# The last two expert pairs reach their tokens by mask products, and the end is summed in PSUM

## The chip, the cores and the metric

The kernel runs on one core of a Trainium2 chip. The metric is the device time in microseconds (us) of one execution. Before the change three runs gave 1459.68, 1459.9 and 1463.1 us, median 1459.9.

The core has five instruction queues: TensorE (PE; its weight loads are shown as PEld), VectorE (DVE), ScalarE (ACT), GpSimd (POOL) and SyncE (SP, which only issues transfers here). Each runs its own program in order; they meet at semaphores. Sixteen DMA engines move data between HBM and the on-chip memory SBUF. Matrix products land in PSUM, eight banks, here two tensors of four banks each, `psv` and `pss`.

## The reference

Two blocks over 512 tokens of width 1024, all in fp32. The change is in the last stage of the second block, a mixture of 32 experts, and in the norm behind it:

```
weights = gp * ew                       # two experts per token, ids eid
acc = sum over e of ((silu(t @ wi[e]_a) * (t @ wi[e]_u)) @ wo[e]) * gate[e, token]
x   = x + gt_m * acc
out = x * rsqrt(mean(x * x) + eps) * final_norm_g
```

## The kernel before

**Experts by pairs.** The 32 experts are done as 16 pairs (`NP = 16`). Per round each expert takes up to 64 tokens (`CAP`), so a pair fills 128 rows; further rounds follow only where an expert has more tokens than that, and with these inputs the trace shows one round. For pair n, buffer k = n % 2:

- GpSimd gathers the pair's 128 token rows from HBM (`gather`), and TensorE turns them (`turn_pair`), VectorE scales them into `xe`.
- TensorE multiplies by the first weights (`first`, L1569, into `pss`), ScalarE takes the silu (L2343), VectorE the product of the two halves (L3380), TensorE turns the result (`turned_hid`, L1579), ScalarE copies it to SBUF (L2347), TensorE multiplies by the second weights (`second`, L1588, into `psv`).
- VectorE scales by the output gate into `yb` (`gated`, L2675), and GpSimd scatters the 128 rows of `yb` to `y_dram` in HBM (`result`, L2583): row `token` for a token's first expert, row `512 + token` for its second. One scatter waits for the one before it.

Weights arrive through SP's queue, 6 MB a pair, into a ring of three.

**The last pair takes another way.** Pair 15 is not scattered. Early on, GpSimd builds a `mask` (L2623 to L2627): for each tile of 128 tokens a 128 x 128 matrix that holds, for token and slot, the token's weight where that slot of pair 15 belongs to it, and 0 elsewhere. TensorE turns it (L1666) just ahead of pair 15's first product, ScalarE copies it to `mask_t` (L2363), and behind the loop one product of `mask_t` with `yb` per tile (L1680, two column halves of 512) gives each token what pair 15 contributes to it.

**The end.** SP reads back, per tile of 128 tokens, the rows `x3` (L1875) and the two rows of `y_dram` per token into `ygat` (L1887), as soon as pair 14's scatter has landed (L1882), tiles in the order 1, 2, 0, 3. For tiles 1, 2 and 3 VectorE adds the two weighted rows to `x3` (`weighted`, L3431), then the mask product from PSUM (`add_last`, L2678). Tile 0 is "folded": ScalarE scales its two rows (L2385) and TensorE adds them and `x3` to the mask product in PSUM by products with the identity (L1689). Then for each tile: squares and their sum and a root on ScalarE (`root_of`, L2378, L2379), a reciprocal and one scaling on VectorE (`scaled`, L3444, L3445), and the output transfer (L1891).

The order is written out by hand for each engine; no planner takes part.

Of the kernel before, what the change touches and what calls it, by code (L numbers as in the profile page):

```python
# [11 lines left out]
ALU = mybir.AluOpType  # L12
# [259 lines left out]
def build(nc, a, out, dumps):  # L272
    ctx = ExitStack()
    with ctx:
# [25 lines left out]
        cols = sb("cols", V_N)  # L300
        ccols = sb("ccols", CONV_K * 24)
        csilu = sb("csilu", KC, 32)
        mod = sb("mod", 48, 2)
# [7 lines left out]
        dn_rt = small[:, 192:256].rearrange("p (a q h) -> p a q h", a=2, q=NT)  # L311
        gb = sb("gb", NT, 32)
        gain = sb("gain", 3 * KC)
        gpar = sb("gpar", 3, 16)
        arow = sb("arow", 2, WC)
# [244 lines left out]
        rkept = at(14 * K, NT, 2, CAP)  # L560
        mask_t = at(14 * K, NT, P)
        mask = arow.rearrange("p a n -> p (a n)").rearrange("p (t x n) -> p t x n", t=NT, x=2)
        last_wt = picked.rearrange("p t n -> p (t n)")[:, 0:4 * NT].rearrange("p (t k x) -> p t k x", t=NT, k=2)
        last_in = picked.rearrange("p t n -> p (t n)")[:, 4 * NT:6 * NT].rearrange("p (t k) -> p t k", k=2)
        READ = (1, 2, 0, 3)
        END = (1, 2, 0, 3)
        FOLDED = (0,)
        MASKED = (1, 2, 3, 0)

        def end_banks(t):  # L570
            return (psv, psv, pss, pss)[t][:, 2 * (t % 2):2 * (t % 2) + 2, :]

# [281 lines left out]
        def _(pe):  # L854
# [729 lines left out]
            def second_half(banks_, k, n, before):  # L1584
                for c0, o in zip((0, 512), banks_):
# [6 lines left out]
                    m.then_inc(s["full_v"], 1)  # L1592

            assert jobs["s"] % 4 == S_MOE, jobs["s"]
            v0, s0 = jobs["v"], jobs["s"]
            rounds = rounds_of(pe)
            with pe.Fori(0, rounds) as r:
# [62 lines left out]
                second(NP - 3, None)  # L1660
                first(NP - 2, "wout_used")
                turned_hid(NP - 2, "win_used")
                second(NP - 2, None)
                pe.wait_ge(s["table_ready"], NT + 1)
                for t in range(NT):
                    m = tr(pss[:, s0 % 4, t * P:(t + 1) * P], mask[:, t, :, :].rearrange("p x n -> p (x n)"), ident)  # L1666
                    if t == 0:
                        m.then_inc(s["wout_used"], 1)
                m.then_inc(s["mask_turned"], 1)
# [5 lines left out]
            pe.wait_ge(s["mask_kept"], rounds)  # L1675
            pe.wait_ge(s["yb_ready"], rounds * NP)
            for t in MASKED:
                o = end_banks(t)
                for c in range(2):
                    m = mm(o[:, c, :], mask_t[:, t, :], yb[:, 1, c * 512:(c + 1) * 512], start=True,  # L1680
                           stop=t not in FOLDED)
                if t in FOLDED:
                    for n, rows_ in enumerate((x3[:, t, :], ygat[:, 0, t, :], ygat[:, 1, t, :])):
                        if n:
                            pe.wait_ge(s["x3_raw"], NT + n)
                        else:
                            pe.wait_ge(s["ld_tile", t], 96)
                        for c in range(2):
                            m = mm(o[:, c, :], ident, rows_[:, c * 512:(c + 1) * 512], start=False, stop=(n == 2))  # L1689
                m.then_inc(s["last_ready"], 1)  # L1690

        @block.sync
        def _(sp):
# [183 lines left out]
            load(rowf, a["final_norm_g_2"].rearrange("(a n) -> a n", a=1).partition_broadcast(P), "ld_rowf")  # L1877
            for t in READ[:2]:
# [4 lines left out]
            for t in READ:  # L1883
                if t in READ[2:]:
# [12 lines left out]
        def _(act):  # L1897
# [451 lines left out]

            raised = {s["sil_ready"]: NP, s["hidT_ready"]: NP, s["free_s"]: NP, s["chain_s"]: 2 * NP, s["mask_kept"]: 1}  # L2350
            followed = {s["full_s"]: 2 * NP, s["sil_used"]: NP, s["mask_turned"]: 1}
            rounds = rounds_of(act)
            with act.Fori(0, rounds) as r:
                L.enter(r, raised, followed)
                silu_of(0, 0)
                for n in range(NP - 3):
                    silu_of((n + 1) % 2, 2 * n + 1)
                    hid_turned(n % 2, 2 * n + 2)
                hid_turned(1, 2 * NP - 5)
                silu_of(0, 2 * NP - 4)  # L2360
                hid_turned(0, 2 * NP - 3)
                L.need(s["mask_turned"])
                L.did(A(mask_t.rearrange("p t n -> p (t n)"), pss[:, q0 % 4, :], ACT.Copy), s["mask_kept"])  # L2363
                silu_of(1, 2 * NP - 2)
                hid_turned(1, 2 * NP - 1)
                L.leave(0)
# [3 lines left out]
            def root_of(n):  # L2370
                t = END[n]
                if t in FOLDED:
                    act.wait_ge(s["last_ready"], MASKED.index(t) + 1)
                    x = end_banks(t).rearrange("p c n -> p (c n)")
                else:
                    act.wait_ge(s["x3_ready"], NT + n + 1 - sum(u in FOLDED for u in END[:n]))
                    x = x3[:, t, :]
                L.did(A(ygat[:, 0, t, :], x, ACT.Square, accum_out=ss[:, t:t + 1]), s["sq_ready"])  # L2378
                L.did(A(ss[:, t:t + 1], ss[:, t:t + 1], ACT.Sqrt, bias=eps, scale=1.0 / DM), s["rs_out"])  # L2379

            root_of(0)
            for t in FOLDED:
                act.wait_ge(s["ld_tile", t], 96)
                for k in range(2):
                    ins = A(ygat[:, k, t, :], ygat[:, k, t, :], ACT.Copy, scale=ewt[:, t, k:k + 1])  # L2385
                    L.did(ins, s["sq_ready"], [s["x3_raw"]])
            for n in range(1, NT):
                root_of(n)

        @block.gpsimd  # L2390
        def _(pool):
# [224 lines left out]
            L.did(TT(last_in, last_in, ewt, ALU.mult))  # L2616
            L.did(TT(last_wt, pick[:, :, :, NE - 2:NE], last_in.unsqueeze(3).broadcast_to([P, NT, 2, 2]), ALU.mult))

# [3 lines left out]

            L.did(TT(mask, rkept[:, :, 0, :].unsqueeze(2).broadcast_to([P, NT, 2, CAP]), per_slot_of(0, 0, 2), ALU.mult))  # L2623
            for x in range(2):
                part = rkept[:, :, 0, :]
                L.did(TT(part, rkept[:, :, 1, :], per_slot_of(1, x, 1)[:, :, 0, :], ALU.mult))
                L.did(TT(mask[:, :, x, :], mask[:, :, x, :], part, ALU.add), s["table_ready"] if x else None)  # L2627
            last = last_of(pool)
# [9 lines left out]
            with pool.Fori(0, last) as i:  # L2638
                for k in range(2):
# [4 lines left out]
                    result(i, k)  # L2644
            result(last, 0)
            for k in range(2):
                pool.wait_ge(s[f"xg_k{k}"], last * 16 + 32)
                pool.wait_ge(s[f"st_y{k}"], last * 16 + (32 - 16 * k))

        @block.vector  # L2650
        def _(dve):
# [775 lines left out]
            def weighted(n):  # L3427
                t = END[n]
                dve.wait_ge(s["ld_tile", t], 96)  # L3429
                for k in range(2):  # L3430
                    L.did(V.scalar_tensor_tensor(x3[:, t, :], ygat[:, k, t, :], ewt[:, t, k:k + 1], x3[:, t, :],  # L3431
                                                 ALU.mult, ALU.add))

            def add_last(n):
                t = END[n]
                dve.wait_ge(s["last_ready"], MASKED.index(t) + 1)
                add(x3[:, t, :], x3[:, t, :], end_banks(t).rearrange("p c n -> p (c n)"), s["x3_ready"])

            def scaled(n):
                t = END[n]  # L3440
                x = end_banks(t).rearrange("p c n -> p (c n)") if t in FOLDED else x3[:, t, :]
# [3 lines left out]
                L.did(V.scalar_tensor_tensor(x3[:, t, :], x, r, rowf, ALU.mult, ALU.mult), s["out_ready"])  # L3445
# [30 lines left out]
```

## Time and profile before

| | |
|---|---|
| median of three runs | 1459.9 us |
| profiled execution, its own time | 1459.99 us |
| its span | 1457.9 us |
| TensorE busy | 1384.6 us, 95% of the span |
| VectorE, ScalarE, GpSimd busy | 49%, 27%, 29% |
| mean granted TensorE clock | 0.98 |

The span runs from the first to the last instruction; the 2.09 us between it and the profiled execution's time lie outside. The shares of busy time are averages over stages with different limits, so they say little on the last 30 us, which the change is about. These are read from the chain of waits (what released what, back from the last instruction), from each engine's timeline and from the transfers' times from issue to landing. Times are counted from the start of the span. One product of 128x512 appears as two records of TensorE.

### The profile page before, as it was taken

What the parts mean: (1) busy time and instruction counts of PE and PEld (TensorE: products, weight loads), DVE (VectorE), ACT (ScalarE), POOL (GpSimd) and SP (SyncE); (2) the same over time, 40 slices, a digit from 0 to 9 for tenths busy, and PEclk for the clock granted to TensorE, in tenths of its full rate; (3) what the DMA queues carried; (4) which work ended last, traced back from release to release, by engine and by line L of the source; (5) the groups of instructions that cost most, each with busy time, mean ns of one, the idle gap of its engine ahead of it and who ended that gap; (6) DMA issues with size and microseconds to landing.
All of it is one profiled execution on the core that took longest, in us unless ns stands there. A gap on an engine that the chain in (4) does not pass through costs nothing. (4 is left out here: it accounts for less than half of the span.)

```text
span 1457.9 us, 21812 instructions
## 1 busy us (share of the span) xinstructions
PE 1384.6 (95%) x8394; PEld 951.9 (65%) x8394; DVE 714.0 (49%) x1256; ACT 390.9 (27%) x799; POOL 428.1 (29%) x321
## 2 busy tenths in 40 slices
PE   7998999999999999998999999999999989998786
PEld 5864555886554447887888877878877874332232
DVE  5260572123438997779543334461355454332225
ACT  3312564102443233432220012330264020000002
POOL 3411020730003716656273635134201003211110
PEclk9999999999999999999999999999999999999999
DMA  8226210122111123331614220231323878999996
GB/s 326 82 97 262 114 59 29 58 87 116 59 59 58 61 84 117 118 118 59 245 58 177 87 116 2 115 76 68 135 63 134 329 259 319 417 419 420 422 413 254
DMA packets 48438, 236.57 MB, mean 162 GB/s; under 512 B 12135, under 2 KB 13423, under 8 KB 27600
## 3 DMA queue, kind: packets, MB, share of 16 engines
q1 hardware_dynamic: 42720, 224.54, 39.6%
q0 software_dynamic: 5040, 8.27, 1.6%
q10 hardware_dynamic: 576, 2.36, 0.4%
q8 instruction: 68, 1.11, 0.3%
q14 instruction: 34, 0.28, 0.1%
HBM read 223.72 MB, written 21.51 MB: 168 GB/s over the span
## 5 line engine op out<-in xcount | busy, mean ns | idle before, releaser
L926 PE MATMUL psv<-arena 128*128 128x256 f32 x1648 | 361.1, 379 | 0.0
L926 PEld LDWEIGHTS psv<-arena 128*128 128x128 f32 x1648 | 313.0, 190 | 43.3 <-issue 1.0
L2678 DVE TENSOR_TENSOR arena<-arena,psv 128x512 f32<-128x512 f32 (+1 forms) x99 | 68.6, 693 | 275.9 <-PE psv L926 273.7
L888 PE MATMUL psv<-arena,wslot 128*128 128x512 f32 x384 | 170.7, 598 | 0.0
L1569 PE MATMUL pss<-arena 128*64 128x512 f32 x432 | 122.1, 635 | 14.9 <-DMA arena<-w_expert_in 14.2
L888 PEld LDWEIGHTS psv<-arena,wslot 128*128 128x128 f32 x384 | 71.2, 190 | 83.2 <-issue 82.8
L888 PE MATMUL pss<-arena 128*128 128x512 f32 (+1 forms) x256 | 106.2, 568 | 1.4 <-ACT arena L2046 1.4
L2910 DVE SCALAR_TENSOR_TENSOR arena<-psv,ccols,arena 128x510 f32<-128x510 f32 (+1 forms) x96 | 71.9, 749 | 50.1 <-ACT arena L2102 46.7
L926 PE MATMUL psv<-arena,wslot 128*128 128x256 f32 x384 | 86.3, 380 | 2.3 <-DVE arena L2678 1.3
L1569 PEld LDWEIGHTS pss<-arena 128*64 128x64 f32 x432 | 38.2, 145 | 70.3 <-issue 70.1
L1912 ACT ACTIVATE arena<-pss 128x512 f32<-128x512 f32 (+2 forms) x89 | 51.5, 578 | 114.2 <-PE pss L888 57.4
L926 PE MATMUL psv<-wslot,arena 128*128 128x256 f32 x320 | 76.5, 396 | 5.6 <-ACT arena L1971 2.5
L888 PEld LDWEIGHTS pss<-arena 128*128 128x128 f32 x256 | 47.7, 190 | 51.6 <-issue 48.4
L926 PEld LDWEIGHTS psv<-arena,wslot 128*128 128x128 f32 x384 | 72.6, 190 | 13.2 <-issue 2.3
L2456 POOL TENSOR_TENSOR arena<-wslot 128x1024 f32<-128x1024 f32 x11 | 26.4, 2396 | 178.4 <-PE pss L1076 91.9
L926 PEld LDWEIGHTS psv<-wslot,arena 128*128 128x128 f32 x320 | 63.0, 199 | 16.7 <-ACT arena L1971 3.7
L2474 POOL TENSOR_TENSOR arena<-arena 128x1024 f32<-128x1024 f32 x20 | 49.1, 2453 | 81.0 <-DVE arena L2771 35.8
L3380 DVE TENSOR_TENSOR arena<-pss,arena 128x256 f32<-128x256 f32 x16 | 6.8, 424 | 129.6 <-ACTq L240 129.6
L2675 DVE TENSOR_TENSOR arena<-arena 128x512 f32<-128x512 f32 (+2 forms) x64 | 50.5, 789 | 32.8 <-ACT arena L2058 22.3
L1588 PE MATMUL psv<-arena 128*64 128x512 f32 x236 | 54.8, 598 | 2.9 <-ACTq L240 1.6
L2343 ACT ACTIVATE arena<-pss 128x256 f32<-128x256 f32 x16 | 6.1, 384 | 185.0 <-PE pss L1569 185.0
L2456 POOL TENSOR_TENSOR arena<-arena 128x1024 f32<-128x1024 f32 x10 | 23.8, 2384 | 101.3 <-PE psv L926 101.2
(420 smaller groups left out, 2071.4 us busy)
## 6 DMA issues: line engine op xcount, KB each, us to landing
wslot<-w_blocks SPq DMA_DIRECT2D x56, 1024.0 KB, 5.0
arena<-w_blocks SPq DMA_DIRECT2D x30, 1024.0 KB, 6.0
arena<-w_expert_out SPq DMA_DIRECT2D x29, 1024.0 KB, 24.6
arena<-w_expert_in SPq DMA_DIRECT2D x28, 1024.0 KB, 26.6
arena<-w_expert_in SPq DMA_DIRECT2D x28, 512.0 KB, 8.4
arena<-w_expert_in SPq DMA_DIRECT2D x6, 2048.0 KB, 24.8
y_dram<-arow SPq DMA_DIRECT2D x1, 4096.0 KB
arena<-c_pool SPq DMA_DIRECT2D x4, 1024.0 KB, 9.1
```

Source lines behind the costliest of these rows:

```text
L888: m = mm(o, l, r, start=(n == 0), stop=(n == len(pairs) - 1))
L926: m = mm(o[:, j * HALF_T:(j + 1) * HALF_T], l[:, c, j * P:(j + 1) * P], r[:, c, :], start=new and j == 0 and c == 0, stop=j == 1 and c == ...
L1569: m = mm(o[x * CAP:(x + 1) * CAP, :], xe[:, k, c, x * CAP:(x + 1) * CAP], win[2 * w + x][:, c, :], start=(c == 0), stop=(c == KC - 1))
L1588: m = mm(o[x * CAP:(x + 1) * CAP, :], hidT[:, k, c, x * CAP:(x + 1) * CAP], wout_home(n, x, c)[:, c0:c0 + 512], start=(c == 0), stop=(c == 1))
L1912: L.did(A(dst, src, func, **kw), s[sig] if sig else None, [s["free_s"]])
L2343: L.did(A(sil[:, k, :], pss[:, (q0 + job) % 4, 0:DE], ACT.Silu), None, [s["sil_ready"]])
L2456: L.did(TT(part[0], a21, a22, ALU.add), s["part_ready"])
L2474: L.did(TT(term[n], lo, hi, ALU.subtract), s["term_ready"])
L2675: L.did(V.tensor_tensor(o, x, y, ALU.mult), *sig)
L2678: L.did(V.tensor_tensor(o, x, y, ALU.add), *sig)
L2910: L.did(V.scalar_tensor_tensor(o[:, lo:hi], b[:, lo + m:hi + m], tap(j, k), o[:, lo:hi], ALU.mult, ALU.add), s["conv_ready"] if k == 4 els ...
L3380: L.did(V.tensor_tensor(hid[:, k, :], pss[:, (s0 + job) % 4, DE:2 * DE], sil[:, k, :], ALU.mult), s["hid_ready"], [s["free_s"], s["sil_use ...
```

## The change

Pairs 14 and 15 both go by masks; nothing of either is scattered.

- GpSimd builds two masks instead of one. The second lies where early tensors of the program lay, which are put together in one tensor `early_kit` for it.
- TensorE turns both masks (8 transposes instead of 4) behind pair 14's first product, into the two PSUM banks that pair 15 will use next; ScalarE copies both out.
- `of_pair(k, t, ...)` is the product of mask k with `yb[k]` for tile t. For two tiles (`EARLY`) the product of pair 14 stands inside pair 15's work, one on either side of `turned_hid(15)`.
- SP's readback waits for the scatter of pair 13 (L1882 before).
- All four tiles are now summed in PSUM: `x3` enters by identity products (`rows_as_they_are`) for each tile, after VectorE has added the weighted rows to it; for one tile (`SCALED`, tile 0) ScalarE scales the rows and they enter by identity products too. The tiles' order is 0, 2, 3, 1. VectorE's `add_last` is gone, and norm and scaling read PSUM.

```diff
-        MASKED = (1, 2, 3, 0)
+        END = (0, 2, 3, 1)
+        SCALED = END[0]
+        EARLY = (0, 2)
...
+            def of_pair(k, t, start, stop):
+                o = end_banks(t)
+                for c in range(2):
+                    m = mm(o[:, c, :], mask_t[k][:, t, :], yb[:, k, c * 512:(c + 1) * 512], start=start, stop=stop)
+                return m
+            def rows_as_they_are(t, rows_, stop):
+                o = end_banks(t)
+                for c in range(2):
+                    m = mm(o[:, c, :], ident, rows_[:, c * 512:(c + 1) * 512], start=False, stop=stop)
+                return m
...
                 first(NP - 2, "wout_used")
+                pe.wait_ge(s["table_ready"], NT + 1)
+                for k in range(2):
+                    for t in range(NT):
+                        m = tr(pss[:, (s0 + 2 + k) % 4, t * P:(t + 1) * P],
+                               masks[k][:, t, :, :].rearrange("p x n -> p (x n)"), ident)
+                m.then_inc(s["mask_turned"], 1)
                 turned_hid(NP - 2, "win_used")
                 second(NP - 2, None)
-                (4 transposes of the one mask)
-                first(NP - 1, None)
+                pe.wait_ge(s["mask_kept"], r + 1)
+                first(NP - 1, "wout_used")
+                pe.wait_ge(s["yb_ready"], r * NP + (NP - 1))
+                of_pair(0, EARLY[0], True, False)
                 turned_hid(NP - 1, "win_used")
+                of_pair(0, EARLY[1], True, False)
                 second(NP - 1, None)
                 pe.drain().then_inc(s["wout_used"], 1)
-            (L1676 to L1690: per tile one mask product, and for tile 0 three identity products)
+            t = SCALED
+            pe.wait_ge(s["ld_tile", t], 96)
+            rows_as_they_are(t, x3[:, t, :], False)
+            for k in range(2):
+                pe.wait_ge(s["x3_raw"], NT + 1 + k)
+                rows_as_they_are(t, ygat[:, k, t, :], False)
             pe.wait_ge(s["yb_ready"], rounds * NP)
+            of_pair(1, t, False, True).then_inc(s["last_ready"], 1)
+            for n, t in enumerate(END[1:]):
+                if t not in EARLY:
+                    of_pair(0, t, True, False)
+                of_pair(1, t, False, False)
+                pe.wait_ge(s["x3_ready"], NT + 1 + n)
+                rows_as_they_are(t, x3[:, t, :], True).then_inc(s["last_ready"], 1)
...
-                sp.wait_ge(s[f"st_y{k}"], rounds * (NP // 2 * 16) + 16 * (1 - k))
+                sp.wait_ge(s[f"st_y{k}"], rounds * (NP // 2 * 16))
...
-            result(last, 0)
...
-            weighted(0)
-            add_last(0)
             weighted(1)
-            add_last(1)
+            weighted(2)
             dve.wait_ge(s["ld_rowf"], 16)
             scaled(0)
             weighted(3)
-            add_last(3)
             for n in range(1, NT):
                 scaled(n)
```

TensorE's program inside the loop, from pair 15's first product to its second (`pss<-arena 64x512` is the first product, `psv<-arena 64x512` the second, the rows of 128x128 the turning of the hidden rows). Before:

```order
L1569 MATMUL pss<-arena 64x512 x8
L1622 REGISTER_ALU
L1569 MATMUL pss<-arena 64x512 x8
L1639 REGISTER_ALU
L1609 REGISTER_ALU
L1579 MATMUL pss<-const,arena 128x128 x2
L1603 REGISTER_ALU x2
L1588 MATMUL psv<-arena 64x512 x8
```

And now:

```order
L1576 MATMUL pss<-arena 64x512 x8
L1642 REGISTER_ALU
L1576 MATMUL pss<-arena 64x512 x8
L1604 MATMUL psv<-arena 128x512 x2
L1659 REGISTER_ALU
L1629 REGISTER_ALU
L1586 MATMUL pss<-const,arena 128x128 x2
L1604 MATMUL pss<-arena 128x512 x2
L1623 REGISTER_ALU x2
L1595 MATMUL psv<-arena 64x512 x8
```

Two products of pair 14's mask, of two column halves each (L1604), have come in, one ahead of the turning and one behind it.

TensorE's program from the loop's end to its own (the rows of 128x512 are mask products, where they name `const` identity products). Before:

```order
L1597 COMPARE_AND_BRANCH
L1676 REGISTER_ALU
L1680 MATMUL psv<-arena 128x512 x2
L1680 MATMUL pss<-arena 128x512 x4
L1680 MATMUL psv<-arena 128x512 x2
L1689 MATMUL psv<-arena,const 128x512 x6
```

And now:

```order
L1617 COMPARE_AND_BRANCH
L1610 MATMUL psv<-arena,const 128x512 x6
L1705 REGISTER_ALU
L1604 MATMUL psv<-arena 128x512 x2
L1604 MATMUL pss<-arena 128x512 x2
L1610 MATMUL pss<-arena,const 128x512 x2
L1604 MATMUL pss<-arena 128x512 x4
L1610 MATMUL pss<-arena,const 128x512 x2
L1604 MATMUL psv<-arena 128x512 x4
L1610 MATMUL psv<-arena,const 128x512 x2
```

Fourteen column halves have become 24, and the identity products of tile 0, which stood last, stand first.

## Rows read from the trace of the kernel before

**Rows 1.** Chain of waits, its last part: start, duration, what.

```profile
1423.66 6.46 DMA y_dram<-arena
...
1434.74 11.70 DMA arena<-y_dram
...
1453.54 1.28 DVE arena L3445
```

**Rows 2.** Timeline of TensorE, 1400 to 1458: start, duration, instruction, records, idle before.

```profile
1416.90 0.50 PE L1579 MATMUL pss<-const,arena 128*128 128x128 f32 x2 [1.14 <-DVEq L240]
1418.19 3.65 PE L1588 MATMUL psv<-arena 128*64 128x512 f32 x16 [0.79 <-ACTq L240]
1421.77 0.66 PE L1666 MATMUL pss<-const,arow 128*128 128x128 f32 x4
1422.36 7.09 PE L1569 MATMUL pss<-arena 128*64 128x512 f32 x32
1430.59 0.50 PE L1579 MATMUL pss<-const,arena 128*128 128x128 f32 x2 [1.14 <-DVEq L240]
1431.88 3.65 PE L1588 MATMUL psv<-arena 128*64 128x512 f32 x16 [0.79 <-ACTq L240]
1436.38 1.98 PE L1680 MATMUL psv<-arena 128*128 128x512 f32 x4 [0.85 <-DVEq L240]
...
1443.35 5.32 PE L1689 MATMUL psv<-arena,const 128*128 128x512 f32 x12
```

**Rows 3.** Timeline: pair 13's scatter, and SP's x3 issues.

```profile
1410.92 1.01 POOL L2583 DMA_INDIRECT y_dram<-arena  x1 [7.17 <-POOLq L2635]
...
1417.69 0.91 SPq L1875 DMA_DIRECT2D arena<-x_dram  x2
```

**Rows 4.** Transfers by issue: that scatter, second x3, last weights, first readback; size, us to landing.

```profile
y_dram<-arena POOLq DMA_INDIRECT x1, 8.1
...
arena<-x_dram SPq DMA_DIRECT2D x1, 512.0 KB, 14.0
...
arena<-w_expert_out SPq DMA_DIRECT2D x1, 1024.0 KB, 30.0
...
arena<-y_dram SPq DMA_DIRECT2D x1, 512.0 KB, 3.8
```

**Rows 5.** A stretch: PE, PEld, DVE, ACT, POOL busy, PEclk, DMA share, GB/s.

```profile
1428.00:1430.00 2.00, 1.45 (x8) 0.28 (x4) 0.00 (x0) 0.38 (x1) 0.00 (x0) 1.00 0.17 70
```

**Rows 6.** Timeline of GpSimd, where it builds the mask, to its next gather.

```profile
1222.39 1.05 POOL L2623 TENSOR_TENSOR arow<-arena 128x512 f32<-128x512 f32 x1
1223.52 0.62 POOL L2626 TENSOR_TENSOR arena<-arena 128x256 f32<-128x256 f32 x1
...
1225.02 0.62 POOL L2626 TENSOR_TENSOR arena<-arena 128x256 f32<-128x256 f32 x1
...
1229.71 0.18 POOL L2589 COPY arena<-arena 128x1 uint32 x1 [3.27 <-DVEq L240]
```

**Rows 7.** Timeline of ScalarE and VectorE at the end.

```profile
1422.47 0.60 ACT L2363 ACTIVATE arena<-pss 128x512 f32<-128x512 f32 x1 [4.65 <-PE pss L1666]
...
1436.61 2.60 DVE L3431 SCALAR_TENSOR_TENSOR arena<-arena 128x1024 f32<-128x1024 f32 x2 [0.34 <-DVE arena L2675]
...
1442.74 2.42 ACT L2385 ACTIVATE arena<-arena 128x1024 f32<-128x1024 f32 x2 [0.70 <-DMA arena<-y_dram]
...
1448.77 1.02 ACT L2378 ACTIVATE arena<-psv 128x1024 f32<-128x1024 f32 x1 [2.03 <-PE psv L1689]
...
1449.92 0.29 ACT L2379 ACTIVATE small<-small,const 128x1 f32<-128x1 f32 x1
...
1453.34 0.16 DVE L3444 RECIPROCAL small<-small 128x1 f32<-128x1 f32 x1
```

**Rows 8.** Timeline of weight loads (PEld) in the identity products, first and last.

```profile
1443.35 0.19 PEld L1689 LDWEIGHTS psv<-arena,const 128*128 128x128 f32 x1 [0.24 <-issue]
...
1447.65 0.19 PEld L1689 LDWEIGHTS psv<-arena,const 128*128 128x128 f32 x1 [0.24 <-issue]
```

More of the change, by code:

```diff
@@ L300, in build @@
         cols = sb("cols", V_N)
-        ccols = sb("ccols", CONV_K * 24)
-        csilu = sb("csilu", KC, 32)
+        early_kit = sb("early_kit", CONV_K * 24 + KC * 32 + NT * 32 + 3 * 16)
+        ccols = early_kit[:, 0:CONV_K * 24]
+        kit_at = CONV_K * 24
+        csilu = early_kit[:, kit_at:kit_at + KC * 32].rearrange("p (c n) -> p c n", n=32)
+        kit_at += KC * 32
+        gb = early_kit[:, kit_at:kit_at + NT * 32].rearrange("p (t n) -> p t n", n=32)
+        kit_at += NT * 32
+        gpar = early_kit[:, kit_at:kit_at + 3 * 16].rearrange("p (a n) -> p a n", n=16)
         mod = sb("mod", 48, 2)
@@ L560, in build, with by_bank @@
         rkept = at(14 * K, NT, 2, CAP)
[L561 to L567, printed above, removed]
-        MASKED = (1, 2, 3, 0)
+        mask_t = [at(24 * K, NT, P), at(14 * K, NT, P)]
+        masks = [early_kit[:, 0:2 * NT * CAP].rearrange("p (t x n) -> p t x n", t=NT, x=2),
+                 arow.rearrange("p a n -> p (a n)").rearrange("p (t x n) -> p t x n", t=NT, x=2)]
+        last_wt = picked.rearrange("p t n -> p (t n)")[:, 0:8 * NT].rearrange("p (t k x) -> p t k x", t=NT, k=2)
+        last_in = picked.rearrange("p t n -> p (t n)")[:, 8 * NT:10 * NT].rearrange("p (t k) -> p t k", k=2)
+        END = (0, 2, 3, 1)
+        SCALED = END[0]
+        EARLY = (0, 2)
         def end_banks(t):
-            return (psv, psv, pss, pss)[t][:, 2 * (t % 2):2 * (t % 2) + 2, :]
+            return (psv[:, 1:3, :], psv[:, 0:4:3, :], pss[:, 0:2, :], pss[:, 2:4, :])[t]
+        def by_bank(row):
+            return row.rearrange("p (c n) -> p c n", c=2)
         def scratch(name, *shape):
@@ L1877, in _ @@
             load(rowf, a["final_norm_g_2"].rearrange("(a n) -> a n", a=1).partition_broadcast(P), "ld_rowf")
[L1878 removed]
+            for t in END[:2]:
                 x3_again(t)
             for k in range(2):
[L1882 to L1884 removed]
+                sp.wait_ge(s[f"st_y{k}"], rounds * (NP // 2 * 16))
+            for t in END:
+                if t in END[2:]:
                     x3_again(t)
@@ L2362, in _ @@
                 L.need(s["mask_turned"])
-                L.did(A(mask_t.rearrange("p t n -> p (t n)"), pss[:, q0 % 4, :], ACT.Copy), s["mask_kept"])
+                for k in range(2):
+                    L.did(A(mask_t[k].rearrange("p t n -> p (t n)"), pss[:, (q0 + 2 + k) % 4, :], ACT.Copy),
+                          s["mask_kept"] if k else None)
                 silu_of(1, 2 * NP - 2)
@@ L2371, in root_of @@
                 t = END[n]
[L2372 to L2378, printed above, removed]
-                L.did(A(ss[:, t:t + 1], ss[:, t:t + 1], ACT.Sqrt, bias=eps, scale=1.0 / DM), s["rs_out"])
[L2381 to L2387, printed above, removed]
+                act.wait_ge(s["last_ready"], n + 1)
+                L.did(A(by_bank(ygat[:, 0, t, :]), end_banks(t), ACT.Square, accum_out=ss[:, t:t + 1]), s["sq_ready"])
+                L.did(A(ss[:, t:t + 1], ss[:, t:t + 1], ACT.Sqrt, bias=eps, scale=1.0 / DM), s["rs_out"])
+            t = SCALED
+            act.wait_ge(s["ld_tile", t], 96)
+            for k in range(2):
+                ins = A(ygat[:, k, t, :], ygat[:, k, t, :], ACT.Copy, scale=ewt[:, t, k:k + 1])
+                L.did(ins, s["sq_ready"], [s["x3_raw"]])
+            for n in range(NT):
                 root_of(n)
@@ L2616, in _ @@
             L.did(TT(last_in, last_in, ewt, ALU.mult))
-            L.did(TT(last_wt, pick[:, :, :, NE - 2:NE], last_in.unsqueeze(3).broadcast_to([P, NT, 2, 2]), ALU.mult))
+            L.did(TT(last_wt, pick[:, :, :, NE - 4:NE], last_in.unsqueeze(3).broadcast_to([P, NT, 2, 4]), ALU.mult))
             def per_slot_of(k, x, n):
                 return last_wt[:, :, k, x:x + n].unsqueeze(3).broadcast_to([P, NT, n, CAP])
[L2623 to L2627, printed above, removed]
+            for k in range(2):
+                L.did(TT(masks[k], rkept[:, :, 0, :].unsqueeze(2).broadcast_to([P, NT, 2, CAP]),
+                         per_slot_of(0, 2 * k, 2), ALU.mult))
+            for k in range(2):
+                for x in range(2):
+                    part = rkept[:, :, 0, :]
+                    L.did(TT(part, rkept[:, :, 1, :], per_slot_of(1, 2 * k + x, 1)[:, :, 0, :], ALU.mult))
+                    L.did(TT(masks[k][:, :, x, :], masks[k][:, :, x, :], part, ALU.add),
+                          s["table_ready"] if k == x == 1 else None)
             last = last_of(pool)
@@ L2644, in _ @@
                     result(i, k)
-            result(last, 0)
             for k in range(2):
                 pool.wait_ge(s[f"xg_k{k}"], last * 16 + 32)
-                pool.wait_ge(s[f"st_y{k}"], last * 16 + (32 - 16 * k))
+                pool.wait_ge(s[f"st_y{k}"], last * 16 + 16)
         @block.vector
```

36 lines of the change are left out of this document (5 added, 31 removed).

## The prediction

> **What bounds the kernel now.** I read the chain of waits first, because only its last links can move the end. Its last 34 us are one story [rows 1]: the scatter of pair 14 (6.46 us until its rows lie in y_dram), then the readback of y_dram queued behind it, whose last transfer is issued at 1434.74 and needs 11.70 us, then VectorE. So a transfer, not an engine, sets the end, and the obvious reading is: let the readback start earlier and the end comes earlier. Next I read TensorE's timeline of the same stretch [rows 2]. TensorE is in order and idles there in four small gaps: 1.14 us before pair 14's transposes, 1.14 and 0.79 us around pair 15's, 0.85 us before the mask products of the end. After 1443.35 + 5.32 = 1448.67 it has nothing more to do, 9 us before the span ends. So it has slack, and the question is how much of it the change spends.
>
> **The change, part by part.** All starts from the profiled execution: span 1457.9, own time 1459.99, hence 2.09 us outside the span; its time is 0.1 us above the median of 1459.9.
>
> *The scatter of pair 14 goes, and the readback waits for pair 13's instead.* Pair 13's scatter is issued at 1410.92 and lands 8.1 us later, 1419.0 [rows 3, 4]; pair 14's landed at 1423.66 + 6.46 = 1430.12 [rows 1]. So SP may issue the readback 11.1 us earlier. Not all of that is transfer time won: of the two early x3 tiles, issued 0.46 us apart from 1417.69, the second needs 14.0 us, because the last weights, which took up to 30.0 us, are still in the same queue [rows 3, 4]. It lands at about 1432.2, although the 16 DMA engines are on average only 0.17 busy from 1428 to 1430 [rows 5]: a few of them are behind, a transfer has landed only when its slowest part has, and the y rows queue behind it there. From the first y transfer's landing (1430.14 + 3.8 = 1433.94) to the last's (1434.74 + 11.70 = 1446.44) [rows 1, 4] lie nine more half-megabyte reads: 1.39 us each. Tile 0's two y reads then land by 1432.2 + 2 x 1.39 = 1435.0 at the latest, the last tile's no later than 1446.44. I take these late ends for the waits below; the early end is up to 11 us sooner.
>
> *Mask building on GpSimd.* Added are one 128x512 product and two pairs of 128x256 operations: 1.13 + 2 x 1.50 = 4.1 us by the distances of the starts [rows 6]. GpSimd then waited 3.27 us for VectorE before its next gather, so that gather and the scatter behind it are issued 0.9 us later. The gather fetches a pair whose turn is two pairs away, and the two products of one pair alone take TensorE 7.09 + 3.65 us [rows 2]. I take nothing; were that cover gone it would be 0.9 us.
>
> *Transposes of the masks: 4 before, 8 now, and moved from behind the second product of pair 14 to ahead of its turning.* Four cost 1422.36 - 1421.77 = 0.59 us; eight cost 1.2 us and now stand in the 1.14 us gap in which TensorE waited for VectorE [rows 2]. So they are hidden but for 0.1, and pair 15 starts 0.59 us sooner, at 1421.77. ScalarE copies both masks out, 2 x 0.60 us [rows 7], behind pair 14's turned rows and 3 us ahead of their use; TensorE's new wait for them has only pair 15 queued behind it and is over before.
>
> *Two early products of pair 14 (tiles 0 and 2), inside pair 15.* A 128x512 product with 128 weights is two records, one every 0.43 us: ten distances between weight loads from 1443.35 to 1447.65 [rows 8]. So each early product, two column halves, is 4 x 0.43 = 1.72 us. The first stands in the 1.14 us gap before pair 15's transposes (+0.58), the second in the 0.79 us gap behind them (+0.93) [rows 2]. VectorE and ScalarE, which TensorE waited for, work meanwhile. Pair 15's second product then starts at 1431.88 - 0.59 + 0.58 + 0.93 = 1432.80 and ends 3.65 us later, 1436.45. Bounds: all hidden, 1434.94; nothing hidden and no 0.59 won, 1438.97.
>
> *The end of TensorE's program: 14 column halves became 24.* Before: 4 tiles x 2 mask halves and 6 identity halves, 14 in all. Now for tile 0: 2 + 4 identity, 2 mask; tile 2: 2 mask, 2 identity; tiles 3 and 1: 4 mask, 2 identity each: 8 + 4 + 6 + 6 = 24, that is 48 records. TensorE does them in order, all behind pair 15's second product, though the six identity halves of tile 0 need nothing of pair 15. It starts after the drain and the loop's branch: between 0 and 0.85 us (the gap seen before, which ended with VectorE) behind 1436.45; I take 0.3, since VectorE's own step out of the loop took 0.34 [rows 7]. So 1436.75 + 48 x 0.43 + 0.16 (5.32 less 12 x 0.43, the last record's tail) = 1457.55.
>
> Does it wait on the way? Tile 0 scaled on ScalarE: rows at 1435.0 + 2.42 [rows 7] = 1437.4, needed at 1436.75 + 1.72 = 1438.5. Tile 2: landing by 1437.8, plus 2.60 on VectorE, needed at 1436.75 + 20 x 0.43 = 1445.35. Tile 1, last: 1446.44 + 2.60 = 1449.0 (VectorE does it behind tile 0's scaling, about 1449.6), needed at 1436.75 + 44 x 0.43 = 1455.7. So no wait: TensorE alone bounds the end.
>
> *VectorE loses three adds.* They stood behind the landing; now VectorE waits for TensorE, so this gives nothing.
>
> *What follows the last product.* ScalarE starts 0.10 us after it (1448.77 against 1448.67) and needs until 1449.92 + 0.29, 1.44 us; VectorE 0.10 later, 0.20 for the reciprocal (1453.34 to 1453.54) and 1.28 [rows 1, 7]; then output and end 1457.9 - (1453.54 + 1.28) = 3.08. In sum 1457.55 + 0.10 + 1.44 + 0.10 + 0.20 + 1.28 + 3.08 = 1463.75, span, and 1465.8 with the 2.09: 5.9 us slower than the median, 0.40%. The change frees the readback and hands the end to TensorE.
>
> **Rivals.** *Faster: TensorE keeps up and the readback stays the bound.* That wants records closer than 0.43 us. For it: in the experts' first products, with weights of half the width (128*64), 32 records take 7.09 us, 0.22 each [rows 2]. Against it: the end's products have full weights (128*128), and twelve such records in a row took 5.32. At 0.22 TensorE would follow tile 1's rows at 1449.0, end at 1449.0 + 4 x 0.22 + 0.16 = 1450.1, and 6.2 us behind it the span: 1458.4 in all. The mechanism decides for faster once a record costs less than (1451.7 - 1436.75) / 48 = 0.31 us.
>
> The Trainium skill, "TensorE: Matmul & The Clock Gate", section "Back-to-back issue gap", gives about 131 ns for each matmul of 512 columns in a sustained stream of weight loads and matmuls; with the four passes of an fp32 product ("FP8 and Floating Point Precision", section "TensorE Precision Notes") 24 halves would cost about 12.6 us, an estimate, and the time would be about the 1458 of this rival. The trace does not agree: 0.86 us a half is what the weight loads' distance shows, at the upper of the clock's two levels, 2.4 GHz (granted 1.00 just before, from 1428 to 1430 [rows 5]).
>
> *No change that can be told.* A measurement of this kernel tells about 0.3%, 4.4 us, from none. If both early products vanish in the gaps and the end's first product starts at once, TensorE begins at 1434.94 and the sum is 1464.0, 4.1 us above the median. For it: the two gaps are 1.93 us together and the identity product of tile 0's x3 needs no other engine. Against it: 3.44 us of work do not fit in 1.93.
>
> *Slower still: tile 0's rows come late and TensorE, in order, stands before the first identity product.* If tile 0 landed only when the third tile did before (ScalarE's scaling began at 1442.74 after a wait for y_dram [rows 7]), TensorE starts 6 us later: 1471.8. Against it: tile 0 is now first in the queue, and its y rows are issued from 1419.
>
> **How the numbers follow.** Forecast, TensorE-bound at 1465.8: 0.71. No change: 0.20. Late rows: 0.04. Faster: 0.05. The range: below, the "hidden" sum of 1464.0 less 1 us, since the last output transfer then has the DMA engines to itself: 1463.0; above, the loop's exit at 0.85 (+0.55), 0.9 for GpSimd's gather, 0.1 for the transposes, 0.14 for each of two new borders between half and full weights (1421.77 less 1418.19 + 8 x 0.43 [rows 2]): 1467.6, and rounded up, 1468.0. Slower by over 0.3%: 0.75; within 0.3%: 0.20; faster: 0.05.
>
> **What would show it.** Right: in the profile after, TensorE runs without a gap from about 1437 to 1457 with 48 records on two lines, SP's readback starts near 1419, the chain ends in TensorE, ScalarE, VectorE and the output instead of the transfer, and GpSimd has one scatter fewer. Wrong: TensorE idle between those products, waiting for a load or for VectorE; pair 15's second product still starting at 1431.9; or records closer than 0.43 us.

## The result, and the profile after

The changed kernel takes 1466.11 us (median of 14 runs, 1463.76 to 1466.95); the kernel before, on the same chip, 1461.22 us (14 runs, 1456.66 to 1463.78). The ratio is 1.0032, 95% interval 1.0024 to 1.0040: about 4.7 us slower (3.5 to 5.8). The profiled execution took 1466.89 us, its span 1465.1 us.

The chain of waits of the changed kernel, its last part (start, duration, what; it answers to [rows 1]):

```profile
1436.62 0.41 issue
1437.03 5.41 PE psv L1610 x12
...
1456.17 1.73 PE psv L1610 x4
...
1457.99 1.12 ACT arena L2397 x2
...
1459.13 0.30 ACT small L2398
...
1459.53 0.17 DVE small L3459
...
1459.73 1.28 DVE arena L3460
```

Where a scatter and a transfer stood before, TensorE now stands. TensorE's timeline (start, duration, instruction, records, idle before; it answers to [rows 2]):

```profile
1416.14 0.66 PE L1685 MATMUL pss<-const,early_kit 128*128 128x128 f32 x4
1416.64 0.60 PE L1685 MATMUL pss<-const,arow 128*128 128x128 f32 x4
1417.36 0.50 PE L1586 MATMUL pss<-const,arena 128*128 128x128 f32 x2
1418.65 3.65 PE L1595 MATMUL psv<-arena 128*64 128x512 f32 x16 [0.79 <-ACTq L240]
1422.13 7.04 PE L1576 MATMUL pss<-arena 128*64 128x512 f32 x32
1429.10 1.98 PE L1604 MATMUL psv<-arena 128*128 128x512 f32 x4
1430.92 0.39 PE L1586 MATMUL pss<-const,arena 128*128 128x128 f32 x2
1431.15 1.88 PE L1604 MATMUL pss<-arena 128*128 128x512 f32 x4
1432.96 3.65 PE L1595 MATMUL psv<-arena 128*64 128x512 f32 x16
1437.03 5.41 PE L1610 MATMUL psv<-arena,const 128*128 128x512 f32 x12 [0.41 <-issue]
...
1456.01 1.88 PE L1610 MATMUL psv<-arena,const 128*128 128x512 f32 x4
```

The gaps of 1.14, 1.14 and 0.79 us that the prediction counted [rows 2] are filled, of the one of 0.85 there remain 0.41, and from 1437.03 to 1457.89 nothing is waited for. The readback and the engines behind it (timelines of SP, ScalarE and VectorE, answering to [rows 3, 7]):

```profile
1419.46 2.30 SPq L1909 DMA_DIRECT2D arena<-y_dram  x4
...
1435.10 2.42 ACT L2403 ACTIVATE arena<-arena 128x1024 f32<-128x1024 f32 x2 [1.48 <-DMA arena<-y_dram]
...
1437.69 2.61 DVE L3452 SCALAR_TENSOR_TENSOR arena<-arena 128x1024 f32<-128x1024 f32 x2 [0.33 <-DVE arena L2696]
1441.11 2.60 DVE L3452 SCALAR_TENSOR_TENSOR arena<-arena 128x1024 f32<-128x1024 f32 x2 [0.82 <-DMA arena<-y_dram]
...
1459.53 0.16 DVE L3459 RECIPROCAL small<-small 128x1 f32<-128x1 f32 x1 [3.66 <-ACT small L2398]
```

The readback is issued at 1419.46, 10.7 us ahead of where pair 14's scatter landed before (1430.12 [rows 1]); VectorE, which was busy to the end, now waits 3.66 us for ScalarE, and ScalarE for TensorE, ahead of the last scaling. Behind that, the last output transfer needs 3.6 us from issue to landing, where each of the four took 2.6 before:

```profile
out<-arena SPq DMA_DIRECT2D x1, 512.0 KB, 3.6
```

### The profile page after: what moved, and what is told of

It reads as the page before. It is cut to its first block, busy times and chain, and to the rows that moved or that the text cites. A ratio compares the mean times of both kernels' runs of the same rounds, so it can differ in the third digit from the quotient of the medians.

```text
span 1465.1 us, 21899 instructions
## 1 busy us (share of the span) xinstructions
PE 1397.2 (95%) x8426; PEld 957.5 (65%) x8426; DVE 710.6 (49%) x1253; ACT 391.4 (27%) x800; POOL 430.9 (29%) x324
## 4 chain that ended last, share of the span: by engine, by line
PE 73%; DVE 14%; DMA 5%; SPq 4%; issue 2%; ACT 1%; POOL 0%; DVEq 0%; ACTq 0%
PE psv L933 34%; PE psv L895 9%; PE pss L895 7%; PE pss L1576 4%; DMA arena<-w_expert_in 4%; DVE arena L2931 2%; SPq L1737 2%; PE psv L1595 2%; DVE arena L2699 2%; PE pss L1083 1%; PE pss L1004 1%; SPq L1748 1%; DVE arena L844 1%; DVE arena L847 1%; DVE arena L3023 1%
## 5 line engine op out<-in xcount | busy, mean ns | idle before, releaser
L2699 DVE TENSOR_TENSOR arena<-arena,psv 128x512 f32<-128x512 f32 x98 | 67.4, 688 | 276.4 <-PE psv L933 274.2
L1576 PE MATMUL pss<-arena 128*64 128x512 f32 x432 | 122.2, 636 | 15.2 <-DMA arena<-w_expert_in 14.5
L2931 DVE SCALAR_TENSOR_TENSOR arena<-psv,early_kit,arena 128x510 f32<-128x510 f32 (+1 forms) x96 | 71.9, 749 | 50.1 <-ACT arena L2124 46.7
L2492 POOL TENSOR_TENSOR arena<-arena 128x1024 f32<-128x1024 f32 x20 | 49.0, 2452 | 81.0 <-DVE arena L2792 35.8
L2699 DVE TENSOR_TENSOR arena<-arena 128x512 f32<-128x512 f32 (+4 forms) x63 | 52.6, 834 | 2.8
```

The source lines that it names most:

```text
L1576: m = mm(o[x * CAP:(x + 1) * CAP, :], xe[:, k, c, x * CAP:(x + 1) * CAP], win[2 * w + x][:, c, :], start=(c == 0), stop=(c == KC - 1))
L2492: L.did(TT(term[n], lo, hi, ALU.subtract), s["term_ready"])
L2699: L.did(V.tensor_tensor(o, x, y, ALU.add), *sig)
L2931: L.did(V.scalar_tensor_tensor(o[:, lo:hi], b[:, lo + m:hi + m], tap(j, k), o[:, lo:hi], ALU.mult, ALU.add), s["conv_ready"] if k == 4 els ...
```

## The experiments

Each kernel is compared with the kernel before on the same chip. The median of before was 1458.76 us beside the early readback and the late transposes, 1459.35 beside the sums on three engines, 1460.61 beside the others.

### TensorE's row made longer

```diff
                 if t not in EARLY:
+                    for _ in range(2):
+                        of_pair(0, t, True, True)
                     of_pair(0, t, True, False)
```

> The changed kernel with the two mask products of pair 14 that stand behind the loop (tiles 3 and 1) done three times each, the first two overwritten: 8 column halves more behind the loop. Theory: every half costs 0.86 us on the path, so +6.9 us on the changed kernel, +11.8 us on the kernel before, and TensorE's row ends 6.9 us later without a gap. Rival (TensorE has slack behind the loop, the end is set elsewhere): under +3 us on the changed kernel.

1472.36 us (5 runs), ratio 1.0086 [1.0073, 1.0099]: 12.6 us above before (10.7 to 14.5), about 7.9 more than the changed kernel's 4.7, where 6.9 were expected and the rival wanted less than 3. TensorE's timeline of its end:

```profile
1434.17 5.41 PE L1610 MATMUL psv<-arena,const 128*128 128x512 f32 x12 [0.58 <-DMA arena<-y_dram]
...
1444.57 7.03 PE L1604 MATMUL pss<-arena 128*128 128x512 f32 x16
...
1460.02 1.88 PE L1610 MATMUL psv<-arena,const 128*128 128x512 f32 x4
```

From its start to its end TensorE takes 27.73 us (1434.17 to 1461.90) where the changed kernel takes 20.86: 6.87 us for eight halves, 0.86 each, and the time follows. The end is TensorE's, at 0.43 us a record. The row also shows how thin the cover of the readback is: TensorE came to the end 2.9 us sooner in this execution and stood idle 0.58 us until tile 0's rows were there, 0.17 more than the 0.41 behind the loop otherwise.

### The readback made late again

```diff
                 sp.wait_ge(s[f"st_y{k}"], rounds * (NP // 2 * 16))
+            sp.wait_ge(s["hid_ready"], NP)
```

> The changed kernel with one wait more on SyncE: the readback of y_dram is issued only when pair 15's hidden rows are ready (about 1430), as late as in the kernel before. Theory (TensorE's row of products sets the end): tile 0's rows land by about 1435 to 1437 as before, ScalarE's scaling ends by about 1439, so TensorE waits by 0 to 1.5 us and the time stays within 1.5 us of the changed kernel, +4.9 to +6.4 us on the kernel before. Rival (the readback still sets the end): the 11 us are lost again, +10 us or more on the kernel before.

1465.41 us (6 runs), ratio 1.0031 [1.0019, 1.0042]: 4.5 us above before, like the changed kernel's 4.7, where the rival wanted 10 or more. Timelines of SP, ScalarE and VectorE, and TensorE's first row of the end:

```profile
1429.99 1.75 SPq L1910 DMA_DIRECT2D arena<-y_dram  x4
...
1435.25 2.42 ACT L2404 ACTIVATE arena<-arena 128x1024 f32<-128x1024 f32 x2 [1.91 <-DMA arena<-y_dram]
...
1442.55 2.60 DVE L3453 SCALAR_TENSOR_TENSOR arena<-arena 128x1024 f32<-128x1024 f32 x2 [1.30 <-DMA arena<-y_dram]
...
1436.76 5.41 PE L1610 MATMUL psv<-arena,const 128*128 128x512 f32 x12 [0.41 <-issue]
```

Issued 10.5 us later than in the changed kernel, tile 0's rows are there 0.15 us later (1435.25 against 1435.10), tile 3's 1.44 us later (VectorE starts on them at 1442.55 instead of 1441.11), and TensorE waits for nothing. The early issue wins little time even for the rows. From issue to landing, the slowest of the eight y transfers of the changed kernel, and the median of the eight when they are issued late:

```profile
arena<-y_dram SPq DMA_DIRECT2D x1, 512.0 KB, 16.3
...
arena<-y_dram SPq DMA_DIRECT2D x8, 512.0 KB, 7.9
```

Issued early, they need 9.4 to 16.3 us, median 13.4, with the 16 DMA engines full (mean busy share 1.00 from 1420 to 1428, 1.04 from there to 1436); issued late they need 3.6 to 11.8, median 7.9, with engines that have room in the same stretches (0.70 and 0.62).

### The readback alone made early, in the kernel before

```diff
-                sp.wait_ge(s[f"st_y{k}"], rounds * (NP // 2 * 16) + 16 * (1 - k))
+                sp.wait_ge(s[f"st_y{k}"], rounds * (NP // 2 * 16))
...
-            result(last, 0)
```

> The kernel before with one thing of the change alone: the readback of the result rows is released by pair 13's scatter, and pair 14 isn't scattered; pair 14's contribution is left out of the output, and no product or sum is put in its place. Theory (in the kernel before VectorE works almost without a break from 1436.6 to 1454.8 us and waits 0.90 us for the rows, so the transfer bounds hardly anything): at most 1 us faster, -0.3 to -1 us. Rival (the late readback is the bound of the end, and the change lost this gain elsewhere): 3 to 11 us faster, with VectorE's work of the end moved as much to the front.

1458.83 us (11 runs), ratio 1.0000 [0.9989, 1.0011]. The rival's 3 us are excluded; the theory's 0.3 to 1 us are too small to be told from nothing. VectorE's wait for the last rows in the kernel before, then its end here:

```profile
1446.53 2.60 DVE L3431 SCALAR_TENSOR_TENSOR arena<-arena 128x1024 f32<-128x1024 f32 x2 [0.90 <-DMA arena<-y_dram]
...
1440.28 2.60 DVE L3430 SCALAR_TENSOR_TENSOR arena<-arena 128x1024 f32<-128x1024 f32 x2 [0.34 <-DVE arena L2674]
...
1449.34 2.61 DVE L3430 SCALAR_TENSOR_TENSOR arena<-arena 128x1024 f32<-128x1024 f32 x2
...
1456.35 1.28 DVE L3444 SCALAR_TENSOR_TENSOR arena<-arena,small 128x1024 f32<-128x1024 f32 x1
```

Its wait for the rows is gone, and it needs 17.35 us from its first sum to its last scaling (1440.28 to 1457.63), 0.86 less than before (1436.61 [rows 7] to 1454.82). In this execution VectorE came to its first sum 3.67 us later than in [rows 7], so the rows had that much longer to land; that the wait goes without this delay is not shown by the trace. But the wait itself was 0.90 us, and the measured times allow 1.6 us at most. So the transfer that ended last in [rows 1] covered barely 0.9 us: VectorE's own 17 us stood right behind it.

### x3 and the sums left on VectorE

```diff
-                of_pair(1, t, False, False)
-                pe.wait_ge(s["x3_ready"], NT + 1 + n)
-                rows_as_they_are(t, x3[:, t, :], True).then_inc(s["last_ready"], 1)
+                of_pair(1, t, False, True).then_inc(s["last_ready"], 1)
...
+                L.did(V.tensor_tensor(by_bank(x3[:, t, :]), by_bank(x3[:, t, :]), end_banks(t), ALU.add), s["x3_ready"])
```

> The changed kernel, but x3 of tiles 2, 3 and 1 is added by VectorE (three adds of 1.2 us, order of VectorE: three weighted tiles, then the adds and scalings) instead of by six identity halves on TensorE. Theory: TensorE's row ends 5.2 us sooner (18 halves), VectorE becomes the bound right behind it (three weighted tiles, three adds, four scalings, 17 us of work from about 1437.7), the end comes 3 to 4 us sooner: +1 to +2 us on the kernel before, so no faster than it although the readback starts 11 us earlier. Rival (the identity halves were hidden): no change, +4.9 us on the kernel before. Rival (the freed readback is worth what it looks): 3 us or more below the kernel before.

1461.20 us (11 runs), ratio 1.0008 [0.9999, 1.0016]: 1.2 us above before (-0.1 to 2.3), as expected; both rivals, +4.9 and -3, lie outside. Most of the loss is gone when six halves (5.2 us) leave TensorE. TensorE's last row, and VectorE's first sum and last scaling:

```profile
1447.58 3.60 PE L1604 MATMUL psv<-arena 128*128 128x512 f32 x8
...
1436.12 2.60 DVE L3454 SCALAR_TENSOR_TENSOR arena<-arena 128x1024 f32<-128x1024 f32 x2 [0.34 <-DVE arena L2698]
...
1454.99 1.28 DVE L3467 SCALAR_TENSOR_TENSOR arena<-arena,small 128x1024 f32<-128x1024 f32 x1
```

TensorE is through at 1451.18 and VectorE works until 1456.27. It bounds the end again, 5.09 us behind TensorE instead of 3.12.

### The early products behind the loop

```diff
-                of_pair(0, EARLY[0], True, False)
                 turned_hid(NP - 1, "win_used")
-                of_pair(0, EARLY[1], True, False)
...
-                if t not in EARLY:
-                    of_pair(0, t, True, False)
+                of_pair(0, t, True, False)
```

> The changed kernel with the two early products of pair 14 (tiles 0 and 2) moved from inside pair 15 to behind the loop. Theory (the two gaps hide about 2.1 of their 3.44 us): pair 15's second product starts 1.3 us sooner, 28 halves follow instead of 24, net +2.1 us on the changed kernel, +7.0 us on the kernel before. Rivals: hidden wholly, then +3.4 us on the changed kernel; not hidden at all, then 0.

1468.43 us (6 runs), ratio 1.0047 [1.0028, 1.0065], 6.9 us above before by the ratio (4.1 to 9.5). The time alone excludes neither rival, which come to +4.9 and +8.3; the six runs spread from 1461.27 to 1471.11. TensorE's timeline decides:

```profile
1421.05 7.04 PE L1576 MATMUL pss<-arena 128*64 128x512 f32 x32
1429.23 0.50 PE L1586 MATMUL pss<-const,arena 128*128 128x128 f32 x2 [1.14 <-DVEq L240]
1430.52 5.35 PE L1595 MATMUL psv<-arena 128*64 128x512 f32 x16 [0.79 <-ACTq L240]
1436.28 1.98 PE L1604 MATMUL psv<-arena 128*128 128x512 f32 x4 [0.41 <-issue]
...
1458.70 1.88 PE L1610 MATMUL psv<-arena,const 128*128 128x512 f32 x4
```

The gaps are back. Pair 15's second product starts 9.47 us behind its first, 1.36 sooner than in the changed kernel (10.83), and the end is 24.30 us long (1436.28 to 1460.58) instead of 20.86, 3.44 more: in the gaps the early products cost 1.36 of their 3.44 us. Not expected: here that second product took 5.35 us instead of 3.65, so 1.7 us of this execution's time are not the theory's. The stretches (PE, PEld, DVE, ACT, POOL busy, PEclk, DMA share, GB/s) show the clock:

```profile
1428.00:1430.00 2.00, 0.59 (x4) 0.31 (x2) 0.42 (x1) 0.62 (x2) 0.00 (x0) 1.00 1.04 418
1430.00:1432.00 2.00, 1.48 (x4) 0.46 (x6) 0.00 (x0) 1.60 (x3) 0.00 (x0) 0.68 1.01 406
1432.00:1434.00 2.00, 2.00 (x8) 0.67 (x6) 0.00 (x0) 0.04 (x1) 0.00 (x0) 0.50 1.04 416
```

The granted clock fell to 0.50, its lower level of 1.2 GHz, behind the two gaps, in a stretch in which TensorE had been busy 0.59 of 2 us. Why here is open: behind the same gaps it did not fall in the kernel before (last runs below).

### The transposes back behind pair 14's second product

```diff
+                turned_hid(NP - 2, "win_used")
+                second(NP - 2, None)
                 (8 transposes of both masks)
-                turned_hid(NP - 2, "win_used")
-                second(NP - 2, None)
```

> The changed kernel with the 8 transposes of the masks put back where the kernel before has its four: behind pair 14's second product and ahead of pair 15's first, with TensorE then waiting for ScalarE's two copies out of PSUM before pair 15 begins. Theory (the changed kernel pays for whatever stands on TensorE's row, so the place matters because the new place is a gap): the row grows by 1.16 us for the transposes and by the wait for the copies, at most 1.23 us more, since pair 15's first product needs the banks that they stand in; pair 15 starts 1.2 to 2.6 us later, TensorE ends as much later, and the time is 1.2 to 2.6 us above the changed kernel, +6 to +7.5 us on the kernel before. Rival (the row of TensorE isn't the bound up to there, the masks' place is irrelevant): 0 on the changed kernel, +4.9 us on the kernel before, with TensorE waiting somewhere behind for something else.

1466.62 us (5 runs), ratio 1.0050 [1.0037, 1.0064]: 7.3 us above before (5.4 to 9.3), where the place not mattering would give the changed kernel's 4.7 (3.5 to 5.8). The two ranges touch, so the time favours the theory and the trace decides. TensorE's timeline:

```profile
1415.59 0.50 PE L1586 MATMUL pss<-const,arena 128*128 128x128 f32 x2 [1.14 <-DVEq L240]
1416.91 3.65 PE L1595 MATMUL psv<-arena 128*64 128x512 f32 x16 [0.82 <-ACTq L240]
1420.50 0.66 PE L1687 MATMUL pss<-const,early_kit 128*128 128x128 f32 x4
1420.99 0.60 PE L1687 MATMUL pss<-const,arow 128*128 128x128 f32 x4
1423.16 7.09 PE L1576 MATMUL pss<-arena 128*64 128x512 f32 x32 [1.57 <-ACT arena L2386]
```

From pair 14's turning to pair 15's first product it is 7.57 us, against 4.77 in the changed kernel: 2.80 more, of which 1.57 is the wait for ScalarE's two copies. The move into the gap is worth these 2.80 us, a little more than the 1.2 to 2.6 expected.

### The sums spread over three engines

The runs above point to a version in which TensorE does the mask products alone and ScalarE and GpSimd, idle there, take over three of the sums.

```diff
+            for i, (n, k) in enumerate(((0, 0), (0, 1), (3, 0))):
+                t = END[n]
+                pool.wait_ge(s["x3_raw"], NT + 1 + i)
+                L.did(TT(x3[:, t, :], x3[:, t, :], ygat[:, k, t, :], ALU.add), s["pool_sums"])
```

> The changed kernel with all of x3 and of the read-back rows taken off TensorE: TensorE does only the mask products (24 halves fewer than all in PSUM would need, two tiles' early), VectorE sums tiles 2 and 3 and half of tile 1, ScalarE scales three rows of tiles 0 and 1 and GpSimd, idle here, adds them to x3 (three additions of about 2.45 us by its rows of the same shape). Theory (after the change the end is bounded by TensorE, and with x3 summed by VectorE by VectorE's 17 us of work; the work can be spread over three engines): TensorE ends near 1446 on the clock of the kernel before, VectorE's last scaling ends about 2.9 us sooner than with x3 summed by VectorE alone, 1458.3 us on a kernel before of 1460.6, 2 to 2.5 us faster than before. Rival (GpSimd's and VectorE's operations lengthen each other when they run together, or the rows of tile 1 are late): no faster than with x3 by VectorE, +0.6 us or more on the kernel before.

1461.18 us (12 runs), ratio 1.0008 [0.9998, 1.0017]: 1.2 us above before by the ratio, where the theory wanted 2 to 2.5 below. It is the rival's first half; for rows VectorE waited only at its start, 0.73 us. VectorE's and GpSimd's timelines:

```profile
1438.08 5.21 DVE L3455 SCALAR_TENSOR_TENSOR arena<-arena 128x1024 f32<-128x1024 f32 x2 [0.73 <-DMA arena<-y_dram]
...
1447.09 1.22 DVE L3461 TENSOR_TENSOR arena<-arena,psv 128x1024 f32<-128x1024 f32 x1
...
1437.27 4.93 POOL L2672 TENSOR_TENSOR arena<-arena 128x1024 f32<-128x1024 f32 x2 [23.06 <-ACTq L240]
1447.42 2.00 POOL L2672 TENSOR_TENSOR arena<-arena 128x1024 f32<-128x1024 f32 x1 [5.22 <-ACTq L240]
```

Beside GpSimd's two additions VectorE's two sums took 5.21 us instead of 2.60; GpSimd's two took 4.93, no longer than the expected 2.45 each. VectorE's work was hardly less than with x3 summed by it: one sum fewer (1.28 us), but tile 0's addition more (1.22). What the version could save was VectorE's waiting, 2.81 us there between first sum and last scaling and 0.28 here, and the 2.6 us of longer sums took that back: from first sum to last scaling it is 20.00 us against 20.15. VectorE's addition that reads PSUM kept its 1.22 us beside GpSimd's third. The Trainium skill, "SBUF — State Buffer", section "Who interferes with whom", says that a VectorE instruction with two inputs in SBUF contends with a GpSimd instruction that reads SBUF, and that, outside VectorE's 2-port modes, one with at most one such input does not. The trace agrees: 5.21 against 2.60, and 1.22 unchanged. TensorE now ended at 1448.03, 10.05 us ahead of VectorE. No kernel here was measurably faster than the one before.

### Both kernels again

> The kernel before once more, profiled. Open: the two profiled executions differ by 6.9 us, the medians by 4.9. Theory (TensorE's gaps around pairs 14 and 15, which the change fills, at times cost the kernel before a fall of the granted clock in a second product, 5.35 instead of 3.65 us, as in two kernels with the gaps open): in one or both of these two runs a second product of pair 14 or 15 takes about 5.4 us, and the run lies 1.7 us higher for it. Rival (the spread comes only from the start of pair 14's first product and its length): both second products take 3.65 us in both runs.

> As the run before it: the kernel before, profiled a third time.

> The changed kernel once more, profiled. Both theories: second products 3.65 us, TensorE's end 24.9 us behind the start of pair 15's second product, first product of pair 14 between 7.1 and 10.1 us by the granted clock. Also open: whether the last output transfer again needs 3.6 us to landing instead of 2.6; if that belongs to the kernel, it does.

> As the run before it: the changed kernel, profiled a third time.

One profiled execution each: 1459.23 and 1458.97 us before, 1465.30 and 1466.94 after. All second products of pairs 14 and 15 took 3.65 us: the theory for the kernel before failed, and the fall seen above is no regular part of it. What moves both kernels is the rival's cause, the start and length of pair 14's first product, which waits for weights; TensorE's row in the third profile of before, then in the third of after:

```profile
1405.61 8.78 PE L1569 MATMUL pss<-arena 128*64 128x512 f32 x32 [2.25 <-DMA arena<-w_expert_in]
...
1406.58 9.59 PE L1576 MATMUL pss<-arena 128*64 128x512 f32 x32 [4.44 <-DMA arena<-w_expert_in]
```

Over all the profiles it started between 1405.61 and 1407.80 and took 7.09 to 10.07 us. Where it took 9.41, in the changed kernel's first profile, the granted clock was 0.50 from 1406 to 1410, after the wait of 4.25 us ahead of it; where it took 7.09, in the kernel with eight more halves, it stayed at 1.00 after a wait of 2.80. The wait's length alone does not decide: behind 2.25 us, the shortest, the product took 8.78. Counted from the end of this product, the three executions of each kernel agree: 44.2 to 44.7 us of time are left before, 50.7 to 50.8 after, 6.2 us apart in the means.

## Why the prediction was right, step by step

The forecast, 1465.8 us, is 0.3 us from the median, and its cause held: the end is TensorE's, at 0.43 us a record. By its steps:

- *What bounded the kernel before.* The prediction read off the chain that a transfer sets the end. It did, but by 0.90 us only; VectorE's work stood right behind it. The sum did not use the transfer as the bound, so this did no harm.
- *Scatter and readback.* Readback near 1419: 1419.46. Tile 0's rows by 1435.0: 1435.10, but not in the way worked out, so this agreement is luck: the second early x3 tile landed 9.9 us after its issue instead of 14.0, near 1428.5, and the two y reads did not follow at 1.39 us each; the first landed near 1428.9, the second took 14.9 us. No wait of TensorE: none. That the early issue gains the end next to no time is shown twice, from the changed kernel and from the one before.
- *Masks on GpSimd.* The gather behind them came 1.3 us later against the masks' start (7.32 us before [rows 6], 8.62 now), where 0.9 was said, and nothing waited for it.
- *Transposes.* Pair 15 starts 15.33 us behind pair 14's first product, 15.91 before: 0.58 where 0.59 was said. Two small differences hide in that: the first product itself took 0.11 us longer (9.41 against 9.30), and from its end to pair 15 it was 0.69 us less (5.92 against 6.61).
- *Early products.* Pair 15's second product starts 10.83 us behind its first, 9.52 before: 1.31 where 1.51 was said.
- *TensorE's end.* From that second product's start to TensorE's last, 24.93 us where 24.75 was said; the loop's exit took 0.41 instead of 0.3, and 48 records took 20.86 us where 20.80 was said.
- *What follows.* 3.12 us to VectorE's end, as said. But the output took 4.09 us to the span's end instead of 3.08, because the last transfer landed 3.6 us after its issue and not 2.6. This term was mis-sized by 1.0 us, and in the direction opposite to the 1 us that the range allowed for it. The cause is open.

In the profiled execution these differences add up: start of pair 14's first product 0.35 later, transposes +0.01, early products -0.20, end +0.18, output +1.01, time outside the span 1.79 instead of 2.09 (-0.30): 1.05 us, and 1466.89 is 1.05 above the forecast's unrounded 1465.84.

Two things the forecast had by luck or not at all. The kernels' gap is about 4.7 us by the ratio and 4.9 by the medians, less than the 5.9 us that was forecast against a median of 1459.9 from three runs; later medians of before lie between 1458.76 and 1461.22. And the three profiled executions of each kernel lie 7.0 us apart in their means (1466.38 and 1459.40), more than the medians on one chip: 0.8 us of that is pair 14's first product, 6.2 what follows it. The changed kernel's executions agree with its median; those of before lie about 2 us below theirs. Three values can do that by chance, since the 14 runs of before spread over 7.1 us (those of the changed kernel over 3.2). Falls of the clock in the gaps that the change fills, 1.7 us each as in two kernels above, would do it too, but no profile of the kernel before has one. It stays open.

The rule on closely issued products, by which the Trainium skill ("TensorE: Matmul & The Clock Gate", section "Back-to-back issue gap") would have given the rival of 1458, is not borne out by the end either: 24 halves took 20.86 us at a granted clock of 1.00. That rival's own sum has a slip that decides nothing: it lets TensorE follow tile 1's rows at 1449.0, where the waits put them at about 1449.6, so it comes to 1458.9 and not 1458.4.

What decided against the change can be put in one line from the runs: it takes off the end at most 0.9 us of waiting for rows (the kernel before with an early readback) and puts 10 halves, 8.6 us, on TensorE, which had room for part of them only, since it had ended 6.15 us before VectorE (1448.67 against 1454.82) and VectorE now needs 3.12 us behind it. In the profiled executions 1.0 us more of the loss is the slower landing of the last output, which this does not explain.

## What to carry to other kernels

The link that ends last in the chain of waits tells what would have to move first, not what moving it is worth: look how long the next engine's work would still take without that wait, here VectorE's 17.35 of 18.21 us. Work that goes to an engine with slack is paid for by its whole row there, and the time follows that row once the slack is spent. A gap in an engine's row is worth what fits in it, 2.08 of 3.44 us here, and the same instructions a few places later can cost 2.8 us more.

## What the runs showed of the hardware

- An early issue can be worth next to nothing: issued 10.5 us sooner, one tile's rows came 0.15 us sooner and another's 1.44, and the transfers took 13.4 us (median) instead of 7.9, with the DMA engines full meanwhile.
- TensorE's clock can fall behind small gaps: in two kernels, behind idle times of 1.14 and 0.79 us, one second product of 16 records took 5.35 us instead of 3.65, with a granted clock of 0.50 or 0.55 there. In the three profiles of the kernel before, with the same gaps, it did not. What decides is open.
- The last output transfer took 3.6 us to landing in all three profiles of the changed kernel and in the four variants that sum all tiles in PSUM; in the kernel before all four outputs took 2.6 in each profile. With x3 summed by VectorE it was the second output that took 3.6. The rows do not show why.
- VectorE's sum of 128x1024 with both inputs in SBUF took 2.28 and 2.90 us beside GpSimd's additions, 1.28 alone; GpSimd's additions were not lengthened.
